# ConvFFN with rolling slots and interleaved down projection, and an output projection over pairs of chunks

### What is the reference?

```python
# per layer l of 2; 2048 latent tokens, at layer 0 also 256 context tokens; D = 1024, D_FF = 2816
z = modulate(rmsnorm(lat, norm1[l]), ...) @ w_in[l]
# attention, short conv, Fourier and pooling branches of z; then four sigmoid gates
g = sigmoid(z[..., OFF_G:].reshape(b, n, 4, D))
y = g[:, :, 0] * o_attn + g[:, :, 1] * o_sc + g[:, :, 2] * o_f + g[:, :, 3] * o_p
lat = lat + m_lat[:, 2] * (y @ w_out)
hf = modulate(rmsnorm(lat, norm2[l]), ...)
u = dwconv3(hf @ w_up, conv_w)                 # width-3 depthwise conv along the tokens
a, bval = u[..., :D_FF], u[..., D_FF:]
lat = lat + m_lat[:, 5] * ((silu(a) * bval) @ w_down)
```

### Which lines change?

FFN: the down projection of a group of blocks is cut into its 40 (32 at layer 1) results and spread over the up projections of the following group; the additions are spread likewise between DVE's conv operations. Each block's conv, SiLU and product are cut into two parts of the token axis, with two zero columns between context and latent tokens in place of separate calls. The hidden blocks go through eight rolling slots in `big`, the down weights through six slots in `mreg` and `VA`; `KTt` holds the second conv half. As `VA` is overwritten, its ones are written again at layer 1. Groups are 4, 4, 4, 4, 3, 3 blocks instead of 4, 4, 4, 4, 4, 2.

Gate stage: `y` of two chunks is kept for all tiles (in `KTt` and `VA`), and each pair of chunks has one output projection with two matmuls to a result, so there are half as many results and additions. The two `w_out` blocks come in one load every second chunk.

```diff
+F0 = [0, 258, 770, 1282, 1794]
+FEND = NT + 2
+GROUPS = [[0, 1, 2, 3], [4, 5, 6, 7], [8, 9, 10, 11], [12, 13, 14, 15], [16, 17, 18], [19, 20, 21]]
+def parts_of(l):
+    return [[0, 1, 2], [3, 4]] if l < DEPTH - 1 else [[1, 2], [3, 4]]
+def downs_of(l):
+    where = {}
+    for g in range(1, len(GROUPS)):
+        spots = [(g, jj, p) for jj in range(len(GROUPS[g])) for p in range(2)][1:]
+        todo = [(g - 1, ti, dch) for ti in full_tiles(l) for dch in range(8)]
+        for n, s in enumerate(spots):
+            where[s] = todo[n * len(todo) // len(spots):(n + 1) * len(todo) // len(spots)]
+    return where
+def split_over(items, n):
+    return [items[i * len(items) // n:(i + 1) * len(items) // n] for i in range(n)]
...
# TensorE, gate stage
-                mm(bk[:, 0:CW[ti]], [(wo[:, dch * 128:(dch + 1) * 128], y)]).then_inc(
+                mm(bk[:, 0:CW[ti]], [(wo[:, h * 1024 + dch * 128:h * 1024 + (dch + 1) * 128], y_at(c - 1 + h, ti)) for h in range(2)]).then_inc(
...
-                        if prev is not None:
+                        if prev is not None and c % 2:
                             out_proj(l, c, prev, False)
                         prev = ti
-                    out_proj(l, c, prev, True)
+                    if c % 2:
+                        out_proj(l, c, prev, True)
...
# TensorE, FFN
+                for g, js in enumerate(GROUPS):
+                    for jj, j in enumerate(js):
+                        for p, tis in enumerate(parts_of(l)):
+                            late = split_over(where.get((g, jj, p), []), len(tis))
+                            for ti, downs in zip(tis, late):
+                                proj(("ua", l, j, ti), ("wup", l, j), 0, ti)
+                                proj(("ub", l, j, ti), ("wup", l, j), 1, ti, last=(ti == full[-1]))
+                                for d in downs:
+                                    down(l, *d)
+                for ti in full:
+                    for dch in range(8):
+                        down(l, len(GROUPS) - 1, ti, dch)
...
# ScalarE, FFN
+                    for p, tis in enumerate(parts_of(l)):
+                        for n, ti in enumerate(tis):
+                            for half, u in enumerate(("ua", "ub")):
+                                if j:
+                                    act.wait_ge(at("cv", l, j - 1, half, 0 if ti < 2 else 1))
+                                evac(pbuf[:, half, fcols(ti)], bank(u, l, j, ti)[:, 0:CW[ti]], (u, l, j, ti), (u, l, j, ti, "sb"))
+                            if n == 0 and (p or j):
+                                silu(j if p else j - 1, 1 - p)
...
# VectorE, FFN: conv_part(j, p, adds) does for each half one multiply and two multiply-adds
# on part p, with the additions of slots[0..6] after each of them and after the product
+                    slots = split_over(adds, 7)
+                    a, b = (c0, 1282) if p == 0 else (1282, FEND)
...
+                        e.tensor_scalar(dst[:, a:b], u[:, a:b], smalls[:, o + 1:o + 2], None, ALU.mult).then_inc(
+                            *up(conv_done, ("tap1", l, j, half, p)))
+                        for d in slots[half * 3]:
+                            add_down(*d)
...
+                for n, (g, jj, p) in enumerate(spots):
+                    conv_part(GROUPS[g][jj], p, where.get(spots[n + 1], []) if n + 1 < len(spots) else [])
...
# GpSimd
+                    pool.wait_ge(at("bdpm-read", l - 1), at("dp", l - 1, len(GROUPS) - 1, 4, 7))
+                    e.memset(VA[:, :, 64:128], 1.0).then_inc(*up(sum_done, ("ones", l)))
```

More of the change, by code:

```diff
@@ L20 @@
 EPS = 1e-6
-GSZ = 4
-NGRP = 6
 _off = {}
@@ L165, in _prep_shared @@
     sh["wup"] = np.stack(wup)
[L166 to L171, removed]
+    sh["wdn"] = np.ascontiguousarray(f(inp["w_down"]).reshape(DEPTH, NFF, 128, 1024))
     cb, rope, dftl, dftc = _consts()
@@ L332, in plan @@
 def plan():
-    ring, tf, rs, tb, mh, yt = Slots(4), Slots(2), Slots(2), Slots(2), Slots(6), Slots(2)
+    ring, tf, rs, tb, mh, wd = Slots(4), Slots(2), Slots(2), Slots(2), Slots(6), Slots(6)
     def norm(l, w, ti):
@@ L383, in plan @@
             ring.add(("wbr", l, c))
-            ring.add(("wout", l, c))
+            if c % 2:
+                ring.add(("wout", l, c))
             for ti in full_tiles(l):
                 rs.add(("acc", l, c, ti))
-                yt.add(("yt", l, c, ti))
                 for i in range(4):
@@ L395, in plan @@
             ring.add(("wup", l, j))
+            wd.add(("wdn", l, j))
     for ti in range(1, 5):
         norm(DEPTH, 0, ti)
-    return ring, tf, rs, tb, mh, yt
+    return ring, tf, rs, tb, mh, wd
 def build_once(first):
@@ L422, in build_once @@
     wup_d = din("wup", [DEPTH, NFF, 128, 8, 256])
-    wdn_d = din("wdn", [DEPTH, NGRP, 128, GSZ, 1024])
+    wdn_d = din("wdn", [DEPTH, NFF, 128, 1024])
     out_d = nc.dram_tensor("out", [SEQ, D], F32, kind="ExternalOutput").ap()
@@ L432, in build_once @@
         hT = sb("hT", [128, 8, NT], BF16)
-        big = sb("big", [128, 8, NT], BF16)
-        pbuf = sb("pbuf", [128, 2, NT], BF16)
-        KTt = sb("KTt", [128, NT], BF16)
+        big = sb("big", [128, 8, FEND], BF16)
+        pbuf = sb("pbuf", [128, 2, FEND], BF16)
+        KTt = sb("KTt", [128, FEND], BF16)
         VA = sb("VA", [128, 18, 192], BF16)
@@ L450, in build_once @@
         mreg = sb("mreg", [128, 6, 512], BF16)
-        ytp = KTt[:, 0:1024].rearrange("p (a b) -> p a b", a=2)
         epsc = sb("epsc", [128, 1], F32)
@@ L477, in build_once @@
         mh_in = [signal(f"mh_in{i}") for i in range(3)]
-        wdn_in = [signal(f"wdn_in{i}") for i in range(2)]
+        wdn_in = [signal(f"wdn_in{i}") for i in range(6)]
         x_in = [signal(f"x_in{i}") for i in range(2)]
@@ L481, in build_once @@
         cb_in, sm_in, idf_in, bdpm_in = (signal(n) for n in ("cb_in", "sm_in", "idf_in", "bdpm_in"))
-        ringp, tfp, rsp, tbp, mhp, ytpp = plan()
+        ringp, tfp, rsp, tbp, mhp, wdp = plan()
         def ring_at(name):
@@ L526, in res_in, with wdn_at, hid, fcols @@
                 return ("x", ti, k)
-            return ("ffn", l - 1, NGRP - 1 if (ti or l == 1) else NGRP - 1, ti, k)
+            return ("ffn", l - 1, len(GROUPS) - 1, ti, k)
         stage = big[:, :, :].rearrange("p a b -> p (a b)").bitcast(F32)
         bigf = big[:, :, :].rearrange("p a b -> p (a b)")
[L531 to L534, removed]
+        xcs = bigf[:, 0:9216].rearrange("p (t k s c) -> p t k s c", t=18, k=2, s=2)
+        xp = bigf[:, 0:4608].rearrange("p (t c) -> p t c", t=18)
+        cb2 = KTt[:, :]
         ost = stage[:, 0:8192].rearrange("p (z s d) -> p z s d", z=2, s=4)
-        def wslot(g):
-            return big[:, 4 + 2 * (g % 2):6 + 2 * (g % 2), :].rearrange("p a b -> p (a b)")[:, 0:GSZ * 1024]
+        vflat = VA[:, :, :].rearrange("p t c -> p (t c)")
+        mflat = mreg[:, :, :].rearrange("p a b -> p (a b)")
+        def wdn_at(l, j):
+            i = wdp.slot[("wdn", l, j)]
+            if i < 3:
+                return mflat[:, i * 1024:(i + 1) * 1024]
+            return vflat[:, (i - 3) * 1024:(i - 2) * 1024]
+        def hid(j):
+            return big[:, j % 8, :]
+        def fcols(ti):
+            return slice(F0[ti], F0[ti] + CW[ti])
+        def ffn_end(part):
+            return 1280 if part == 0 else FEND
+        def y_at(c, ti):
+            return KTt[:, cols(ti)] if c % 2 == 0 else vflat[:, cols(ti)]
         def br_in(kk, ti):
@@ L622, in out_proj, with down @@
                 wo = ring_at(("wout", l, c))
-                y = ytp[:, ytpp.slot[("yt", l, c, ti)], 0:CW[ti]]
                 for dch in range(8):
                     bk = claim("ob", l, c, ti, dch)
-                    pe.wait_ge(at("wout", l, c), at("yt", l, c, ti))
-                    mm(bk[:, 0:CW[ti]], [(wo[:, dch * 128:(dch + 1) * 128], y)]).then_inc(
+                    pe.wait_ge(at("wout", l, c), at("yt", l, c - 1, ti), at("yt", l, c, ti))
+                    mm(bk[:, 0:CW[ti]], [(wo[:, h * 1024 + dch * 128:h * 1024 + (dch + 1) * 128], y_at(c - 1 + h, ti)) for h in range(2)]).then_inc(
                         *up(acc_done, ("ob", l, c, ti, dch),
-                            frees=([("yt", l, c, ti)] + ([("wout", l, c)] if last else [])) if dch == 7 else []))
+                            frees=([("yt", l, c - 1, ti), ("yt", l, c, ti)] + ([("wout", l, c)] if last else [])) if dch == 7 else []))
+            def down(l, g, ti, dch):
+                js = GROUPS[g]
+                done = ti == 4 and dch == 7
+                bk = claim("dp", l, g, ti, dch)
+                for j in js:
+                    pe.wait_ge(at("wdn", l, j), at("hid", l, j, 1))
+                mm(bk[:, 0:CW[ti]], [(wdn_at(l, j)[:, dch * 128:(dch + 1) * 128], hid(j)[:, fcols(ti)]) for j in js]).then_inc(
+                    *up(acc_done, ("dp", l, g, ti, dch), frees=[x for j in js for x in (("wdn", l, j), ("hid", l, j))] if done else []))
             for gi in range(5):
```

(115 more changed lines are left out.)

### What does the profiler show before the change?

One profiled execution on the slowest core, in us unless ns is written; L12 is line 12 of the kernel. 1 busy time (PEld: TensorE's weight loads), 2 busy tenths in 40 slices (PEclk: granted clock), 3 DMA queues, 4 the chain that ended last, 5 costly groups with the idle time before them and its releaser, 6 DMA issues.

```text
span 3812.2 us, 45710 instructions; the slowest of 8 cores (3792.9 to 3812.2 us)
## 1 busy us (share of the span) xinstructions
PE 3005.3 (79%) x14492; PEld 1275.4 (33%) x14492; DVE 2020.5 (53%) x2612; ACT 1387.5 (36%) x1976; POOL 411.6 (11%) x446
## 2 busy tenths in 40 slices
PE   3378677788989877798876687788899997888876
PEld 2134322223444423344432334222233332333333
DVE  0501442225656578677687304323366667777774
ACT  2321467783111142221223314788611124222224
POOL 0000110002333210000000001100133330000000
PEclk8599889999989878899897898999999998999986
DMA  8353122211011121211100341100011103111102
GB/s 194 65 130 94 37 51 44 39 24 18 18 35 19 35 50 18 34 29 28 28 13 9 83 138 31 29 1 1 1 35 35 35 19 61 33 34 33 29 1 89
DMA packets 56677, 161.77 MB, mean 42 GB/s; under 512 B 5888, under 2 KB 6912, under 8 KB 54912
## 3 DMA queue, kind: packets, MB, share of 16 engines
q0 software_dynamic: 26784, 95.56, 14.6%
q1 hardware_dynamic: 29664, 63.28, 5.4%
HBM read 245.98 MB, written 8.39 MB: 67 GB/s over the span
## 4 chain that ended last, share of the span: by engine, by line
PE 56%; DVE 14%; ACT 11%; DMA 9%; issue 8%; POOL 1%; DVEq 0%; ACTq 0%; SPq 0%; POOLq 0%
PE ps L566 55%; ACT mreg L903 7%; DMA ring<-wbr 3%; DMA mreg<-dftl 3%; DVE tf L969 3%; ACT pbuf L837 2%; DVE mreg L1007 2%; DVE KTt L1007 2%; DVE mreg L1010 2%; DMA ring<-wmod 2%; DMA big<-x 1%; DVE tb L981 1%; DVE tf L1064 1%; DVE latT L1080 1%; POOL tf L1155 1%
## 5 line engine op out<-in xcount | busy, mean ns | idle before, releaser
L566 PE MATMUL ps<-hT,ring 128*128 128x512 bf16 (+1 forms) x6416 | 1438.3, 381 | 79.3 <-DMA ring<-win 29.4
L566 PEld LDWEIGHTS ps<-hT,ring 128*128 128x128 bf16 x6416 | 643.1, 101 | 804.0 <-issue 156.4
L903 ACT ACTIVATE mreg<-ps 128x1024 bf16<-128x1024 f32 (+1 forms) x584 | 567.3, 1017 | 127.5 <-PE ps L566 126.2
L566 PE MATMUL ps<-big 128*128 128x512 bf16 (+1 forms) x1584 | 354.4, 388 | 185.7 <-DVE big L1114 184.1
L566 PE MATMUL ps<-mreg,VA 128*128 128x512 bf16 (+1 forms) x1168 | 357.5, 388 | 106.4 <-ACT mreg L903 98.4
L837 ACT ACTIVATE pbuf<-ps 128x512 bf16<-128x512 f32 (+1 forms) x396 | 203.2, 591 | 638.3 <-PE ps L566 542.4
L911 ACT ACTIVATE tb<-ps 128x512 bf16<-128x512 f32 (+1 forms) x288 | 165.0, 573 | 716.1 <-PE ps L566 709.8
L1080 DVE SCALAR_TENSOR_TENSOR latT<-ps,vecs,latT 128x512 f32<-128x512 f32 x512 | 341.1, 742 | 0.0
L1123 DVE SCALAR_TENSOR_TENSOR latT<-ps,vecs,latT 128x512 f32<-128x512 f32 x384 | 282.6, 750 | 55.7 <-PE ps L566 20.9
L1092 DVE TENSOR_TENSOR tf<-ps,tb 128x512 f32<-128x512 f32 (+1 forms) x216 | 143.0, 662 | 287.4 <-POOL rs L1194 102.8
L566 PEld LDWEIGHTS ps<-big 128*128 128x128 bf16 x1584 | 161.6, 104 | 378.9 <-issue 221.1
(11 more groups left out here) (82 smaller groups left out, 2357.2 us busy)
## 6 DMA issues: line engine op xcount, KB each, us to landing
mreg<-dftl SPq DMA_DIRECT2D x128, 256.0 KB, 2.9
ring<-wmod POOLq DMA_DIRECT2D x48, 512.0 KB, 10.8
ring<-win POOLq DMA_DIRECT2D x48, 512.0 KB, 6.5
ring<-wup POOLq DMA_DIRECT2D x44, 512.0 KB, 5.2
big<-wdn POOLq DMA_DIRECT2D x12, 1024.0 KB, 8.6
mreg<-rope SPq DMA_DIRECT2D x40, 256.0 KB, 2.7
big<-x SPq DMA_DIRECT2D x4, 2048.0 KB, 12.7
out<-big SPq DMA_DIRECT2D x4, 2048.0 KB, 6.8
```

The lines of the kernel that those rows point to most:

```text
L566: ins = e.matmul(out, a, b, start=start and i == 0, stop=stop and i == n - 1)
L903: e.activation(out=mh2_at(n)[:, :, 0:W], in_=ps[:, b0:b0 + 2, 0:W], func=AF.Exp, scale=0.125).then_inc(*up(exp_done, n, frees=[("s", l, pi ...
```

### What were the times without the change?

| what | before |
|---|---|
| time, median of 3 runs | 3932.98 us (3811.74 to 4020.07) |
| profiled execution, its own time | 3813.74 us |
| its span in the trace, slowest core | 3812.2 us |
| PE busy | 3005.3 us, 79% |
| DVE busy | 2020.5 us, 53% |
| ACT busy | 1387.5 us, 36% |
| POOL busy | 411.6 us, 11% |
| chain that ended last | PE 56%, DVE 14%, ACT 11%, DMA 9%, issue 8% |

### Faster or slower?

Run time went down by 6.3%.

| what | before | after |
|---|---|---|
| ratio of the times | 1 | 0.9369, 95% interval 0.9347 to 0.9392 |
| time, median of 4 runs | 3873.03 us (3811.74 to 4020.07) | 3664.8 us (3568.8 to 3862.8) |
| profiled execution, its own time | 3813.74 us | 3575.46 us |
| its span, slowest core | 3812.2 us | 3573.8 us |
| gate stages, layers 0 and 1 | 525.3, 440.2 us | 511.0, 434.4 us |

The kernel became 6.3% faster. By die medians the kernel went from 3804 us (3801 to 3813) to 3563 us (3560 to 3566).

What follows compares the result with a forecast made beforehand. The prediction took TensorE to set the FFN's pace, stopping once per group for DVE. Stops 165 + clock 40 - discount 40, gate stage zero, took 3812.2 to 3647 us; middle set at 3665 us, range 3590 to 3790 us.

Steps and rivals of the forecast that it cites:

- The main cause: FFN, both layers: up projections of the following group fill TensorE's stops at the down projections; about 165 of 184.1 us goes.
- The clock: FFN: the granted clock, at half after each stop, need not recover ten times; another 40 us at most.
- the discount: FFN: 40 us taken off the gain for banks and copies that come late in the tight interleaving.
- The rival of this step: FFN: finer handshakes stop TensorE 2 us in each of 88 conv parts, clock 0.8; about 4030 us; slower 0.03.
- The gate stage: Gate stage: fewer DVE additions (14.7 us waits) offset by weight waits, about 3 us at four places per layer; zero.
- the forecast sum: Whole kernel: 165 + 40 - 40, about 165 us, off the profiled 3812.2 us gives 3647 us.
- The predicted 3665 us: Whole kernel: middle set a little above 3647 us because the runs before spread from 3811.74 to 4020.07 us.

### Why was the prediction right on the direction, and short on the size?

**The main cause was named rightly.** The prediction said that TensorE stops once per group because the down projection needs the last block's product, and that up projections of the next group would fill these stops. Before, they cost 184.1 us in both layers; after, 23.3 us, the last group of each layer. That takes 160.8 us away where 165 were forecast. With each group's down projection put back to the end of its own group, and all else of the change kept, the stops returned, 103.4 us of them, and the span rose from 3573.8 to 3682.6 us.

**It credited one of two halves.** The prediction gave all of this to the up projections that fill the stops. But with the order put back the stops were 8.6 us each, not 15.3: when TensorE runs dry, DVE has the first of the two token parts behind it or nearly so, and TensorE waits for little more than the second, which takes DVE 7.2 us. Taken in this order, the cut took 80.7 us of stops away and the reordering another 80.1. In the FFN stages the cut, with the rolling slots and the copies below, gave 120 us and the reordering 101. The reordering without the cut was not tried; it may well take away most of the stops by itself, so the halves belong to this order.

**The clock.** Up to 40 us were forecast, as the granted clock was at half (0.50, so 1.2 GHz) in and after each stop. In the kernel before, the ten microseconds after each of the ten stops that went had a mean clock of 0.70 to 0.82; an estimate from these is 23 us lost, against the 40 forecast. The FFN's matmuls shrank by 34 us; what the other 11 are, perhaps drain time at waits, is not shown. The granted clock of the two FFN stages rose from 0.91 and 0.92 to 0.98. The Trainium skill, "TensorE: Matmul & The Clock Gate", section "What's actually happening", calls the throttled state the default, which activity releases; this trace agrees, with 1.00 in the 300 us from 1480 us on, where TensorE never stops.

**The step that failed is the discount.** 40 us were taken off for banks and copies that would come late in so tight an interleaving. It measured zero: for 300 us TensorE was 100.00% busy, at the pace of unhindered matmuls, beside a DVE at 85 to 87% (85 to 90 were forecast), and no wait for a copy or an addition is left in the FFN. On the contrary, the 20.8 us that TensorE waited for `pbuf` copies before (layer 0) are gone too, and they stood in no term, since the sum was read from the waits on the product alone. The rival of this step, finer handshakes that stop TensorE 2 us in each of 88 conv parts at a clock of 0.8, did not come: the clock was 0.98. (Its stated 4030 us is 240 + 176 us on top of some 3607 us, without the discount; on top of 3647 us it would be 4063.)

**The gate stage was counted as zero, and is worth 14 to 25 us.** The prediction set DVE's fewer additions (14.7 us of waits) against waits for weights after even chunks (3 us at four places), and called it even. Both were two to three times that: the waits for DVE and GpSimd fell from 29.9 to 0.7 us at layer 0, and those for weights rose from 26.9 to 58.8 us, with 10.0 + 3.1 us at a boundary that had 2.6 + 3.4. So the waits did cancel, by luck. That boundary ends no later because before, the chunk's last output projection ran at DVE's pace, 0.66 us per matmul in the timeline, and its next weights were issued at 928.9 us, now at 922.9. What was gained is in no wait: TensorE's busy time in the stage fell from 448.9 to 432.5 us for the same matmuls (see the last section). The stages are 14 and 6 us shorter in the two profiles. By die medians the gate change gave 14 us alone (3804 to 3790 us) and 25 us beside the new FFN (3588 to 3563 us).

**The sum.** 160.8 (stops) + 20.8 (copies) + 34 (matmul time) + 20 (gate stages of the two profiles) is 236 us of the 238.4 us between the spans; 165 were forecast. Against the profiled span the forecast sum, 3647 us, was 73 us too long, and the profiled execution, 3575.46 us, lies below the stated range of 3590 to 3790 us. The predicted 3665 us met the median of 3664.8 us by luck: that median is the middle between runs of 3575.46 and 3754.14 us.

### What carries over to other kernels?

Where the bottleneck engine stops for a tail of another engine, there are two cures: cut the producer's work so that the tail is short, and give the waiting engine work of the next group. Here the first took away 80.7 us of stops and the second, on top of it, 80.1. Before taking something off for a tight interleaving, look at the helper's load: at 85 to 87% of DVE it cost nothing here. Spreading the deferred work finely was worth 22 us, 0.6%. Halving DVE's additions in the gate stage (some 183 us less work) gave 14 to 25 us, as TensorE had mostly waited for other things, and removing work between two loads uncovers their latency.

### What was not expected of the hardware?

A short wait for a bank costs more than its idle time. In the output projection before, matmuls paced by DVE stand in the trace with 0.38 us each and 0.28 us of idle time, 0.66 us in all, where unhindered ones follow each other every 0.216 us (eight in 1.73 us, in the same stretch before):

```profile
921.85 1.89 PE L566 MATMUL ps<-hT,ring 128*128 128x512 bf16 x8
923.58 0.59 PE L566 MATMUL ps<-big,ring 128*128 128x512 bf16 x2
```

So each such wait adds 0.38 - 0.216 = 0.16 us to the busy time; for the 75 waits of this kind in the gate stage of layer 0 that is an estimated 12 us. The busy time of the stage fell by 16 us, from 448.9 to 432.5, with the same matmuls and the same granted clock of 0.89. The profile models where a matmul ends, so the split of the 0.66 us into busy and idle is its reading; the 0.66 us are not. The Trainium skill, "Perfetto Trace Analysis", section "Identifying the Most-Contended Engine", warns that matmul busy time does not tell how near TensorE is to its limit, and names the arithmetic done and the weight loads' busy share instead; here that agrees, with 206.6 us of weight loads in this stage before and 205.6 after. Its reason, that pipelined matmuls look smaller in the trace, is not what this trace shows: the paced ones look larger.
